# Query and output-projection groups handed out one by one over the attention's units

**Trace summary.** How to read it: one execution, slowest core, us unless ns; L and a number is a source line. 1 busy time by engine, 2 the same in 40 slices (tenths; PEclk the granted TensorE clock), 3 DMA queues, 4 the chain that set the end, 5 groups by cost and what they waited for, 6 DMA issues and landing times.

```text
span 3629.8 us, 65323 instructions; the slowest of 8 cores (3600.8 to 3629.8 us)
## 1 busy us (share of the span) xinstructions
PE 3294.3 (91%) x23648; PEld 1911.2 (53%) x23648; DVE 1778.0 (49%) x4228; ACT 1173.7 (32%) x2886; POOL 154.7 (4%) x298
## 2 busy tenths in 40 slices
PE   2979968878999999999999699889799999999996
PEld 0545534434555555545554355455466666666663
DVE  0244436356666666640002548863576776770006
ACT  2323225553222222211113546655532222221111
POOL 0000000000000000000000000000000000000000
PEclk8989988999999999999999898789899999999998
DMA  9868886674555555553333754204767333334446
GB/s 215 143 132 160 155 160 105 142 190 88 117 117 117 117 117 117 117 104 57 64 58 107 195 118 95 46 1 102 185 120 130 71 70 71 71 68 82 72 72 198
DMA packets 119723, 405.01 MB, mean 112 GB/s; under 512 B 16688, under 2 KB 73072, under 8 KB 90224
## 3 DMA queue, kind: packets, MB, share of 16 engines
q0 software_dynamic: 41904, 283.17, 43.0%
q1 hardware_dynamic: 77504, 117.66, 11.0%
HBM read 620.79 MB, written 40.64 MB: 182 GB/s over the span
## 4 chain that ended last, share of the span: by engine, by line
PE 80%; DMA 6%; DVE 5%; ACT 3%; issue 3%; SPq 3%; DVEq 0%; ACTq 0%; POOL 0%; POOLq 0%
PE ps L544 48%; PE ps L815 18%; PE ps L716 6%; PE ps L561 2%; PE ps L634 2%; DMA R<-xin 2%; SPq L2048 1%; DVE TB L1761 1%; DMA R<-rs 1%; DMA R<-R 1%; PE ps L978 1%; ACT R L1254 1%; DMA R<-w_mod 1%; PE ps L953 1%; SPq L2075 1%
## 5 line engine op out<-in xcount | busy, mean ns | idle before, releaser
L544 PE MATMUL ps<-R,WR 128*128 128x384 bf16 (+6 forms) x10752 | 1875.8, 336 | 73.6 <-DVE F L1831 28.9
L544 PEld LDWEIGHTS ps<-R,WR 128*128 128x128 bf16 x10752 | 1054.6, 99 | 868.6 <-issue 110.7
L815 PE MATMUL ps<-R,WR 128*128 128x450 bf16 (+3 forms) x4224 | 718.4, 332 | 8.6 <-DMA WR<-w_down 8.6
L815 PEld LDWEIGHTS ps<-R,WR 128*128 128x128 bf16 x4224 | 414.3, 98 | 310.2 <-issue 17.7
L1747 DVE TENSOR_TENSOR F<-F 128x384 f32<-128x384 f32 (+3 forms) x114 | 64.7, 571 | 602.0 <-ACT F L1223 600.9
L1307 ACT ACTIVATE F<-F 128x388 f32<-128x388 f32 (+3 forms) x264 | 141.0, 534 | 582.9 <-DVE F L1819 582.8
L1293 ACT ACTIVATE F<-F,SCOL 128x32 f32<-128x32 f32 (+4 forms) x440 | 197.6, 487 | 284.1 <-DVE F L1788 154.0
L1202 ACT ACTIVATE R<-ps 128x258 bf16<-128x258 f32 (+3 forms) x144 | 69.7, 487 | 624.6 <-PE ps L815 588.8
L716 PE MATMUL ps<-R,WR 128*128 128x448 bf16 (+3 forms) x1440 | 261.7, 339 | 7.0 <-DVE R L1953 5.8
L1836 DVE SCALAR_TENSOR_TENSOR R<-F,SCOL 128x32 bf16<-128x32 f32 (+4 forms) x440 | 189.1, 463 | 48.1 <-DVE F L1831 46.8
L716 PEld LDWEIGHTS ps<-R,WR 128*128 128x128 bf16 x1440 | 141.8, 100 | 115.7 <-issue 25.1
(11 more groups left out here) (175 smaller groups left out, 2322.3 us busy)
## 6 DMA issues: line engine op xcount, KB each, us to landing
WR<-w_up POOLq DMA_DIRECT2D x88, 1024.0 KB, 7.9
WR<-w_mod POOLq DMA_DIRECT2D x72, 1024.0 KB, 12.3
WR<-w_down POOLq DMA_DIRECT2D x64, 704.0 KB, 7.2
R<-w_mod POOLq DMA_DIRECT2D x24, 1024.0 KB, 16.1
R<-R SPq DMA_DIRECT2D x256, 85.8 KB, 7.8
WR<-w_in POOLq DMA_DIRECT2D x15, 1024.0 KB, 11.3
rs<-R SPq DMA_DIRECT2D x48, 224.0 KB, 6.0
R<-rs SPq DMA_DIRECT2D x48, 224.0 KB, 5.1
```

What stands on the lines that cost most here:

```text
L544: x = h.matmul(out, lhsT=l, rhs=r, start=(i == 0), stop=(i == n - 1))
L815: x = h.matmul(ps[:, 0:w], lhsT=wt[:, jj, :], rhs=self.hid(layer, t, hh * 22 + jj), start=(hh == 0 and jj == 0), stop=(hh == 1 and jj == 21))
```

**Starting point.**

| what | value |
|---|---|
| time, median of 3 runs | 3634.44 us (3632.4 to 3737.09) |
| the profiled execution's own time | 3631.29 us |
| its span, slowest core (core 6) | 3629.8 us |
| spans of the 8 cores | 3600.8 to 3629.8 us |
| TensorE busy | 3294.3 us, 91% of the span |
| VectorE, ScalarE busy | 1778.0 us (49%), 1173.7 us (32%) |
| mean granted TensorE clock, core 6 | 0.946 |
| row maxima of the 35 attention units (L1959) | first starts at 2152.8, last at 2447.5 us |
| small unit "h", its row maximum | starts at 2304.70 us |
| o-projection of tile 2, first group | starts at 2470.96 us |

**Computes.**

```python
def swa_attention(h, past_k, past_v, past_valid, keep, w_q, w_k, w_v, w_o, sinks, rel_bias):
    q = (h @ w_q).reshape(B, T, N_KV_HEADS, GROUP, HEAD_DIM)      # 32 heads of 64, 4 KV heads
    ...
    Q = min(T, CHUNK)                                              # 64 queries, 192 keys
    ...
    s = jnp.einsum('bnqhgd,bnkhd->bnhgqk', qb, kb,
                   preferred_element_type=jnp.float32) * ATTN_SCALE + bias
    s = jnp.where(valid[None, :, None, None, None, :], s, NEG_INF)
    ...
    mx = jnp.maximum(jnp.max(s, axis=-1, keepdims=True), sink)
    p = jnp.exp(s - mx)
    p = p / (jnp.sum(p, axis=-1, keepdims=True) + jnp.exp(sink - mx))
    o = jnp.einsum('bnhgqk,bnkhd->bnqhgd', p, vb.astype(jnp.float32))
    ...
    return o @ w_o, k_full[:, -keep:], v_full[:, -keep:]
```

**Modification.** In the first half each unit gets one query group, the last unit two, 18 in all; the other six, (14,1), (15,1) and tile 2 of rows 12 to 15, go one by one into units 1 to 7 of the second half. The `w_mod` blocks come after units 5, 11, 14 and 16. In the second half units 8 to 15 get one o-projection group of tile 0 each (before: two each in units 8 to 11), units 16 and 17 one of tile 1 each (before: three each in units 15 and 16). Groups 2 to 7 of tile 1 follow the last unit's scores, three and three between the last transposes. Engines and weight plan follow the same list.

```diff
@@ weight_plan
-                    if b >= 4:
+                    if b in (4, 5):
                         for m in self.attn_mods(b):
                             wide(("mod", 1, m), self.w_mod[1, m])
+                pair = [(3, 2, 0, 1)[(st["w"] + n) % 4] for n in range(2)]
+                for m in self.attn_mods(6):
+                    wide(("mod", 1, m), self.w_mod[1, m])
+                for n, m in enumerate(self.attn_mods(7)):
+                    wide(("mod", 1, m), self.w_mod[1, m], pair[n])
                 for b in range(8):
-                    wide(("o", b), self.w_o[b])
+                    wide(("o", b), self.w_o[b], pair[b] if b < 2 else None)
@@
+    def q_jobs(self, u):
+        first = [(i, t) for i in range(8, 12) for t in range(3)] + [(12, 0), (12, 1), (13, 0), (13, 1), (14, 0), (15, 0)]
+        if u < NU1:
+            return first[u:u + 1] if u < NU1 - 1 else first[u:]
+        return {1: [(14, 1)], 2: [(15, 1)], 3: [(12, 2)], 4: [(13, 2)], 6: [(14, 2)], 7: [(15, 2)]}.get(u - NU1, [])
+
+    def unit_mods(self, u):
+        return self.attn_mods({5: 4, 11: 5, 14: 6, 16: 7}[u]) if u in (5, 11, 14, 16) else []
@@ TensorE's list (ScalarE's and VectorE's follow it)
         for u in range(NU1):
             scores(u)
-            for _ in range((24 * (u + 1)) // NU1 - (24 * u) // NU1):
-                q(8 + nq // 3, nq % 3)
-                nq += 1
-                if nq % 6 == 0:
-                    for b in self.attn_mods(4 + nq // 6 - 1):
-                        mod(1, b)
+            for i, t in self.q_jobs(u):
+                q(i, t)
+            for b in self.unit_mods(u):
+                mod(1, b)
...
         for u in range(NU1, NU):
             g = self.unit(u)
+            n = u - NU1
+            if n == 5:
+                h.wait_ge(*S["qo"](("q", 15, 1)))
+            if n == 12:
+                h.wait_ge(*S["qo"](("q", 15, 2)))
             scores(u)
-            n = u - NU1
-            if 8 <= n < 12:
-                for i in (2 * (n - 8), 2 * (n - 8) + 1):
-                    if i == 0:
-                        h.wait_ge(*S["oo"](NU1 + 4))
-                    pgroup("o", i, 0, T1, self.QT)
-            if 15 <= n < 18:
-                for i in (3 * (n - 15), 3 * (n - 15) + 1, 3 * (n - 15) + 2):
-                    if i == 0:
-                        h.wait_ge(*S["oo"](NU1 + 11))
-                    if i < 6:
-                        pgroup("o", i, 1, T1, self.QT)
+            for i, t in self.q_jobs(u):
+                q(i, t)
+            if 8 <= n < 16:
+                if n == 8:
+                    h.wait_ge(*S["oo"](NU1 + 4))
+                pgroup("o", n - 8, 0, T1, self.QT)
+            if n >= 16:
+                if n == 16:
+                    h.wait_ge(*S["oo"](NU1 + 11))
+                pgroup("o", n - 16, 1, T1, self.QT)
             trans(u - 2)
             pv(u - 3)
         trans(NU - 2)
         pv(NU - 3)
-        pgroup("o", 6, 1, T1, self.QT)
+        for i in (2, 3, 4):
+            pgroup("o", i, 1, T1, self.QT)
         trans(NU - 1)
         pv(NU - 2)
-        pgroup("o", 7, 1, T1, self.QT)
+        for i in (5, 6, 7):
+            pgroup("o", i, 1, T1, self.QT)
         pv(NU - 1)
```

More of the change, by code:

```diff
@@ L1502, in act @@
             softmax(u)
-            for _ in range((24 * (u + 1)) // NU1 - (24 * u) // NU1):
-                q_out(8 + nq // 3, nq % 3)
-                nq += 1
+            for i, t in self.q_jobs(u):
+                q_out(i, t)
             if u >= 3:
@@ L1509, in act @@
                 pb_out(u - 2)
-        h.wait_ge(*S["qo"](("q", 15, 2)))
+        h.wait_ge(*S["qo"](("q", 15, 0)))
         h.activation(out=self.QH.rearrange("p (i q) -> p i q", q=4), in_=self.QT[0][:, :, 0:4], func=AF.Copy).then_inc(*S["qo"].up("qh"))
@@ L1514, in act @@
             n = u - NU1
[L1515 to L1520, removed]
+            for i, t in self.q_jobs(u):
+                q_out(i, t)
+            if 8 <= n < 16:
+                evac("o", n - 8, 0)
+            if n >= 16:
+                evac("o", n - 16, 1)
             o_out(u - 3)
@@ L1524, in act @@
         pb_out(NU - 2)
-        evac("o", 6, 1)
+        for i in (2, 3, 4):
+            evac("o", i, 1)
+        pb_out(NU - 1)
         o_out(NU - 2)
-        pb_out(NU - 1)
-        evac("o", 7, 1)
+        for i in (5, 6, 7):
+            evac("o", i, 1)
         o_out(NU - 1)
@@ L1994, in dve @@
             soft1(u)
[L1995 to L2000, removed]
+            for i, t in self.q_jobs(u):
+                scale_out("q", i, t, T1)
+            for b in self.unit_mods(u):
+                mod(1, b)
             if u:
```

**Effect.** The edit hardly moved the run time (-0.32%).

The changed kernel takes 3627.61 us (median of 14 executions, 3618.77 to 4114.84), the kernel before 3635.69 us (median of 14, 3631.57 to 4151.87). Some executions of either kernel run with the clock of a whole die lowered; the ratio leaves them out and is 0.9968, with a 95% interval of 0.9957 to 0.9978. That is 0.32% faster, or 0.0032 x 3635.69 = 11.6 us.

A forecast was written before the change was run, and what follows sets the result against it. TensorE was taken to limit the first half, VectorE's 7.13 us period the second. Terms -17 - 16 + 12 gave -21 us at best, less a third -14 us: 3620 us, range 3605 to 3636.

The forecast's parts named there:

- First half, forecast -17 us: First half of the attention: six query groups, 17.1 us, leave TensorE; its 17 units take 137 us in place of 154.
- Second half: query groups hide under VectorE's period: Second half of the attention: the six moved query groups fit under VectorE's 7.13 us period and cost nothing there.
- Second half: the eight single o-projection groups hide too, and the periods come to about 7.5 us, -16 us in all: Second half: single o-projection groups also fit under VectorE's period; 16 periods of about 7.5 us, 120 us in place of 136.
- the way to a slower kernel: Single groups don't hold the clock up: some 20 units of 9.6 us or more lose 2 us each, about 3650 us.
- The lumps of three groups leave the loop: Second half: the lump of 48 matmuls in 11.87 us and a like one after it go.
- Tail, forecast +12 us: After the last softmax: six groups of tile 1 instead of two, four more of 3.13 us, 12.5 us, little hidden.
- The third taken off: Whole sum: -21 us cut to -14 for a first-half clock more often at half and added waits of in-order queues.

**Why the prediction was right, and the steps of it that missed.**

The forecast was 3620 us, 14 us faster; the kernel became 11.6 us faster (ratio 0.9968, interval 0.9957 to 0.9978).

**Main cause.** The gain is the six query groups that left the first half of the attention. There TensorE's work set the pace; in the second half VectorE does, with a floor of 7.13 us per unit, and the half grew by 1.7 us only when they came in. With the query part of the change alone (these six groups moved, the other 18 spaced over the first half's units, the modulation blocks in four pairs among them), the first half went from 149.5 to 137.3 us and the second from 143.5 to 145.2, and the kernel took 3612.25 us, a single time, against 3624.88 before on that chip (median of 13). First half, second half and tail (from the last row maximum to the first o-projection matmul of tile 2) together became 10.9 us shorter, as with the whole change (11.0). The o-projection part is worth nothing beyond it: added to the query part, it takes 12.4 us out of the second half (145.2 to 132.8) and puts 12.9 us into the tail (22.9 to 35.8).

The windows of core 0 over the first half, of the kernel before:

```profile
2139.22:2288.68 149.46, 139.16 (x1232) 86.52 (x1230) 121.19 (x213) 101.90 (x367) 6.33 (x12) 0.90 0.40 79
```

and with the query part alone:

```profile
2143.50:2280.90 137.40, 124.85 (x1136) 77.42 (x1134) 117.67 (x207) 96.91 (x353) 5.29 (x10) 0.86 0.37 74
```

TensorE loses 96 matmuls and 14.3 us of busy time, and its idle time grows by 2.3 us (10.3 to 12.6): 14.3 - 2.3 gives the 12 us. The granted clock is no higher, 0.86 against 0.90, so the gain isn't the clock's. The whole change shows the same on all eight cores: in the first half TensorE's busy time falls from 139.1 to 122.0 us (medians), by about the 17.1 us of the groups that left, and its idle time grows from 11.1 to 14.7.

**First half, forecast -17 us, measured -12.8.** The mechanism held; the size did not. The forecast took off the full durations of the six groups, 17.1 us, as if TensorE would be idle no longer than before. It was idle for 3.6 us more in the changed kernel. On core 0 of the kernel with the query part alone, only 14.3 us of busy time went, at a clock of 0.86 in place of 0.90, and idle time took 2.3 us of that back. The length itself, forecast 137 us and measured 136.7, agrees by luck: the forecast started from 154 us, where the slowest core, which it had read, shows 151.9 (2152.8 to 2304.70) and the median of the cores is 149.5, and it took off 4.3 us too much.

Handing the modulation blocks out singly while all 24 groups stayed brought 2.1 us, little more than the 1.5 us by which the median of an unchanged first half varies between kernels. So it is mainly what left that counts. With four groups moved the first half took 140.5 us, between the two. What the even spacing of the query groups does by itself, with all 24 kept there, was not tried.

**Second half: query groups hide under VectorE's period.** That held in the sum. On core 0 of the kernel with the query part alone, the small unit and units 1 to 7, where the groups stand, took 5.6 us more, and units 8 to 11 behind them 3.6 us less, with the granted clock at 1.00 in all four of them. The added matmuls themselves cost nothing in the sum: with six spare groups of those sizes added to the old kernel, whose results nobody empties or reads, the second half took 142.7 us instead of 143.5.

**Second half: the eight single o-projection groups hide too, and the periods come to about 7.5 us, -16 us in all.** This step failed; measured -10.7 us. Spreading tile 0's groups alone made the half 1.0 us longer, not shorter. In the changed kernel, on core 0, units 8 to 16 with the single o-projection groups take 71.8 us, where nine periods of 7.5 would be 67.5; units 1 to 7 with the query groups take 53.7, where seven would be 52.5. What the forecast had named as the way to a slower kernel, that single small groups don't keep the clock up, is real in some of these units. In the changed kernel, windows of core 0 over units 12 and 15:

```profile
2381.30:2390.20 8.90, 8.90 (x55) 5.52 (x54) 6.78 (x11) 6.33 (x21) 0.00 (x0) 0.55 0.01 3
2405.10:2414.30 9.20, 9.20 (x55) 5.35 (x53) 6.80 (x11) 6.51 (x22) 0.00 (x0) 0.55 0.00 0
```

TensorE is busy without a gap at clock 0.55, and the units take 8.9 and 9.2 us. On core 1 the same two units take 7.5 and 7.1 us at 0.99 and 1.00, and units 8 and 13 are slow in their place, 8.8 and 8.6 us at 0.81. So it struck a few units on each core and not twenty; it made up most of the 5.3 us by which the second half missed, and did not turn the forecast.

**The lumps of three groups leave the loop.** They did: the two units that held them take 9.2 and 8.8 us in place of 16.6 and 12.8 on core 0. As the forecast entered it in the tail, six groups of tile 1 now stand behind the last row maximum. They do so in two runs of 48 matmuls, 11.43 and 9.19 us, as long as the lumps were before (11.12 and 9.25 us on that core), so the work only changed its place.

**Tail, forecast +12 us, measured +12.5** (23.3 to 35.8). Right: nothing there hides four more groups.

**The third taken off** for clock and in-order waits turned -21 into -14; the terms came to -11. Half would have been right. One reason given was a lower clock in the first half, and it fell a little, from 0.90 to 0.87 (medians); the other was added waits, and there are 3.6 us of them. They account for the 4.3 us missed there. The other 5.3 us were lost in the second half, by the clock of the single groups, which the forecast had kept apart as its way to a slower kernel and had not put into the sum.

**What to carry to other kernels.**

Filler for TensorE is worth moving between two loops when the rows show that different engines set their pace; price it at the destination by the other engine's period, and at the source by the work that leaves, less the idle time that opens there: 17.1 us left here and the stage became 12.8 us shorter. Work that is shifted within one path, such as groups put behind the loop, has to be entered on both sides, since the loop's gain and the tail's loss cancelled here to half a microsecond. Where a stretch runs at half clock and another engine sets its period, the clock costs nothing there, but the first dense work behind it pays. A single small group in such a stretch can pay too: at clock 0.50 it made a unit 10.2 us long in place of 7.13.

**What the runs showed of the hardware that was not expected.**

With one o-projection group of tile 0 in each unit, and everything else as before, the granted clock went up and down from unit to unit under the same filler: on core 0 unit 10 took 10.18 us at 0.50, unit 12 7.47 us at 1.00 and unit 13 8.45 us at 0.80.

Unit 8 of the second half, with two o-projection groups, takes 11.16 us on core 0 when five empty units stand before it. When the six query groups stand in the units before it, it takes 8.94 to 8.98 us on seven cores and 10.67 us on the eighth; with four of the six there it takes 10.70 to 11.09 us on all eight.

A stretch of the second half with 96 more matmuls in it was 0.8 us shorter than without them, with the granted clock at 0.88 in place of 0.73. Units without filler take 7.13 us at clock 0.50 and at clock 1.00 alike, TensorE being busy for 6.04 of the 7.13 us at the lower one and for 5.02 at the higher.
